# One layer of a hybrid diffusion backbone on 8 cores: single conversions of the weights, a third buffer of normed rows, cached keys behind the first tile

### Which function is being tuned?

```python
def token_mixers(h, ctx_k, ctx_v, rope, p, lam_init):
    proj = h @ p["w_in"]
    u, va, q, k, v, ga, gb = jnp.split(proj, IN_SPLITS, axis=-1)
    a = chunk_gmlp(jax.nn.gelu(u), rmsnorm(jax.nn.gelu(va), p["g_sgu"]), p["w_s"], p["b_s"])
    ...
    if rope is not None:                       # only the latent rows
        q, k = apply_rope(q, cos, sin), apply_rope(k, cos, sin)
    if ctx_k is not None:                      # 512 cached keys and values
        k, v_all = concatenate([ctx_k, k]), concatenate([ctx_v, v])
    o = diff_attention(q, k, v_all, lam)       # 8 heads, two 64-wide maps each
    b = (rmsnorm(o, p["g_subln"]) * (1.0 - lam_init)).reshape(B, T, D_B)
    merged = sigmoid(ga) * (a @ p["w_a"]) + sigmoid(gb) * (b @ p["w_b"])
    return merged @ p["w_o"], k_own, v

def trunk_layer(x, cond, ctx_k, ctx_v, rope, p, lam_init):
    sh1, sc1, g1, sh2, sc2, g2 = split(jax.nn.silu(cond) @ p["w_ada"] + p["b_ada"])
    h = rmsnorm(x, p["g_pre_mix"]) * (1 + sc1) + sh1
    mix, k_own, v_own = token_mixers(h, ctx_k, ctx_v, rope, p, lam_init)
    x = x + g1 * rmsnorm(mix, p["g_post_mix"])
    h = rmsnorm(x, p["g_pre_ffn"]) * (1 + sc2) + sh2
    return x + g2 * rmsnorm(conv_ffn(h, p), p["g_post_ffn"]), k_own, v_own

# D_MODEL 1024, D_FF 2816, 32 prompts of 256 rows (context), 4 latents of 4096 rows
```

### Which lines change?

Four things move. (1) Conversions: `more(count)` issues the next ones from a list; one behind the tiles 1, 3, 5, 6 and 7 of the first stage, two behind the stage, then two before each root of the gating branch in P0's projections (one in later tiles), one per four steps of attention, and one before each root in the merge. A load's semaphore is shared by four conversions. (2) Normed rows get a third buffer in the first stage (in `z`), and the four roots of the next tile's rows are all issued after the second rotary pair, where before two were and two came after the fourth. (3) Cached keys and values are loaded, turned and stored behind the first tile, not ahead of it; small constants that only later stages need are loaded behind the first rows and rotary tables, on a semaphore of their own. (4) The conditioning groups `ada(j + 5)` are issued ahead of a tile, where before four came ahead of the stage and the rest behind tiles.

```diff
@@ semaphores and buffers
-    conv_sem = {k: "conv%d" % (i // 3) for i, k in enumerate(conv_order)}
+    conv_sem = {k: "conv%d" % (i // 4) for i, k in enumerate(conv_order)}
+    CK0 = 2 * NT
+    U3 = 4 + NT * NS1 + NT
+    xnb = [xn[0][:], xn[1][:], z[:, 10240:11264]]
+    def xn_home(u):
+        if u < U3:
+            return xnb[u % 3], max(0, u - 2)
+        return xnb[u % 2], u - 1
@@ pe_program
-        w.wait_ge("cst", 16 * 11)
-        for kt in range(4):
-            trans()
-        w.wait_ge("csl", 2)
-        w.wait_ge("small", 2)
+        w.wait_ge("cst", 64)
+        w.wait_ge("csl", 1)
         for g in range(4):
             ada(g)
...
+            if j == 0:
+                w.wait_ge("csl", 2)
+                for kt in range(4):
+                    trans()
             ada(4 + j)
@@ dve_program
-        normed(("s1", 0, 0))
-        normed(("s1", 0, 1))
+        for s in range(3):
+            normed(("s1", 0, s))
...
                 rope(T)
                 if p == 1:
-                    normed(nx[0])
-                    normed(nx[1])
+                    for s in range(3):
+                        normed(nx[s])
+            normed(nx[3])
             for s in range(NT):
                 evac(hTs[(j + 1) % 2], s, scA, 0, 1 if j + 1 < NS1 else 0, [("p_vt", 8 * j)])
-                if s + 2 < NT:
-                    normed(nx[s + 2])
+            if j == 0:
+                smalls()
+                cached()
@@ pool_program
+        def more(count):
+            for _ in range(min(count, len(left))):
+                convert(left.pop(0))
@@ projections
+                more(2 if t is P0 else 1)
                 root(st[:, c:c + 1], st[:, c + 2:c + 3], 512, 4 * EPS, "rsv")
@@ attention
+                if i % 4 == 3:
+                    more(1)
@@ first stage
         norms(NT)
-        left = list(conv_order)
-        for g in range(4, 8):
-            ada(g)
+        ada(4)
         for j in range(NS1):
+            if j + 5 < 12:
+                ada(j + 5)
             for p in range(4):
                 if p == 0:
                     w.wait_ge("kst%d" % (j % 2), 128 * (j // 2))
                 rope(T, j % 2)
                 if p == 1:
-                    norms(2)
-                if p % 2:
-                    convert(left.pop(0))
-            norms(2)
-            if j < 4:
-                ada(8 + j)
-        for key in left:
-            convert(key)
+                    norms(NT)
+            if j % 2 or j > 5:
+                more(1)
+        more(2)
@@ sp_program
-        for kt in range(4):
-            xload(("ck", kt), ck[kt * 128:(kt + 1) * 128, :], [("xn", n("xn") + 1)])
-            xload(("cv", kt), cv[kt * 128:(kt + 1) * 128, :], [("cvb", kt + 1)])
         pre_load("s1", 0, NT, xs[0:T, :])
...
+        tables(0, T, [])
...
             if j == 0:
+                for kt in range(4):
+                    xload(("ck", kt), ck[kt * 128:(kt + 1) * 128, :], [("xn", n("xn") + 1)])
+                    xload(("cv", kt), cv[kt * 128:(kt + 1) * 128, :], [("cvb", kt + 1)])
+            if j == 1:
                 for g in range(4):
                     w.wait_ge("s1w%d" % g, 16)
                     e.dma_start(out=Wscr[4 + g, :, :], in_=ring[g][:, :]).then_inc(sem["cvk"], 16)
```

More of the change, by code:

```diff
@@ L31 @@
 NSLOT = 4
[L33 to L37, removed]
+SEMS = """aT abd ad0 ad1 ad2 ad3 av bT bo bt car ckst cpA cpB crs csl cst cst2 cvb dng fc1 fc2 fcp fcv fe fl fm fo fpo frc frs fsq fss fth fz1 ga gb
+gfl gm gma gml gp gpd gst h2e halo kld0 kld1 kld2 kld3 kmv kout kst0 kst1 lexp lmul lsum mT ma mb modf mog nks0 nks1 ovc pT p_a p_ada p_dn
+p_e p_g p_ga p_gate p_gb p_kt p_mo p_qk p_s p_u p_v p_vt p_wa p_wb pad pc pm po_u po_v prs pss qmv qrs qss rope0 rope1 rpA rpB rs rsv s1w0
+s1w1 s1w2 s1w3 scab silu small sq_u sq_v ss ssv th_u th_v tr tv uT vc vg vout vp vst0 vst1 wld0 wld1 wld2 wld3 x1 x1st0 x1st1 x1st2 x1st3
+xTa xTd xld0 xld1 xld2 xld3 xn y yo0 yo1 yo2 yo3 z""".split()
 class Walk:
@@ L187, in build_program @@
     nbh = z[:, 8192:9216].rearrange("p (k t) -> p k t", k=8)
-    wsTf = tb[0][:, 0:512].rearrange("p (g q) -> p g q", g=4)
-    lamt = tb[1][:, 0:256].rearrange("p (a b) -> p a b", a=4)
+    wsTf = GF[:, 0:512].rearrange("p (g q) -> p g q", g=4)
+    lamt = GF[:, 512:768].rearrange("p (a b) -> p a b", a=4)
     S = [nc.alloc_psum_tensor("S%d" % i, [128, 1024], F32) for i in range(2)]
@@ L222, in add_x @@
         xuse[key] = (len(xuse) % NSLOT, len(xuse) // NSLOT)
-    for kt in range(4):
-        add_x("ck", kt)
-        add_x("cv", kt)
     for j in range(NS1):
@@ L229, in build_program @@
             add_x("s1", j, s)
+        if j == 1:
+            for kt in range(4):
+                add_x("ck", kt)
+                add_x("cv", kt)
     for s in range(NT):
@@ L243, in build_program, with xn_of @@
             add_x("y", f, s)
+    CK0 = 2 * NT
[5 more added lines that the diff above has]
+        return xnb[u % 2], u - 1
+    def xn_of(k):
+        return (k if k < CK0 else k + 4) + 1
     uend = {}
@@ L321, in trans @@
             for kc in range(8):
-                i = e.transpose(out=PT[b][:, kc, :], in_=xn[u % 2][:, kc * 128:(kc + 1) * 128], identity=ident[:])
+                i = e.transpose(out=PT[b][:, kc, :], in_=xn_home(u)[0][:, kc * 128:(kc + 1) * 128], identity=ident[:])
             i.then_inc(sem["tr"], 1)
@@ L643, in pe_program @@
                     tok(ring[2 + g][:, :].rearrange("p (k n) -> p k n", n=512), s, pb, src).then_inc(sem["p_vt"], 1)
+            if j == 0:
+                w.wait_ge("csl", 2)
+                for kt in range(4):
+                    trans()
             ada(4 + j)
+        w.wait_ge("small", 2)
         rel[7] = ("modf", 4)
@@ L680, in stats @@
             if u >= 4:
-                w.wait_ge("xn", u - 3 + 4)
+                w.wait_ge("xn", xn_of(u - 4))
             square(xb[slot][:], st[:, 4 * (u % 4):4 * (u % 4) + 1], "ss")
@@ L932, in act_program @@
                     w.wait_ge("vst%d" % par, 16 * ((j + 1) // 2))
+                    w.wait_ge("pm", 3)
                     e.activation(out=vloc[par][:, g * 4:(g + 1) * 4, s, 0:128], in_=PB[psb["vt", k]].rearrange("p (h e) -> p h e", h=4),
                                  func=AF.Copy).then_inc(sem["vc"], 1)
+            if j == 0:
+                w.wait_ge("lsum", 2)
+                e.activation(out=lams[:, 2:4], in_=lams[:, 0:2], func=AF.Exp).then_inc(sem["lexp"], 1)
+                n("xT", 4)
+                for kt in range(4):
+                    slot, use = xuse["cv", kt]
+                    w.wait_ge("xld%d" % slot, 16 * (use + 1))
+                    e.activation(out=vloc[0][:, :, kt, 0:128], in_=xb[slot][:, :].rearrange("p (h e) -> p h e", h=8), func=AF.Copy).then_inc(sem["cvb"], 1)
         n("qk", 4 * NS1)
@@ L956, in normed @@
             w.wait_ge("rs", k + 1)
-            if u >= 2:
-                w.wait_ge("tr", u - 1)
+            home, before = xn_home(u)
+            w.wait_ge("tr", before)
             c = 4 * (k % 4)
-            e.tensor_scalar(out=xn[u % 2][:], in0=xb[slot][:], scalar1=st[:, c + 2:c + 3], scalar2=None, op0=ALU.mult).then_inc(sem["xn"], 1)
+            e.tensor_scalar(out=home, in0=xb[slot][:], scalar1=st[:, c + 2:c + 3], scalar2=None, op0=ALU.mult).then_inc(sem["xn"], 1)
         def evac(dst, s, sc, bias, ci, release):
@@ new lines, in dve_program @@
+        w.wait_ge("silu", 1)
+        e.scalar_tensor_tensor(out=cslf[:], in0=cslf[:], scalar=1.0, in1=cv_sb[:], op0=ALU.add, op1=ALU.mult).then_inc(sem["lmul"], 1)
+        w.wait_ge("lmul", 1)
+        e.tensor_scalar(out=csl[:], in0=cslf[:], scalar1=0.5, scalar2=None, op0=ALU.mult).then_inc(sem["csl"], 1)
+        w.wait_ge("pm", 2)
+        for kc in range(8):
+            for ci in range(2):
+                i = e.tensor_scalar(out=crep[:, kc, ci, :], in0=ones_bf[:], scalar1=cslf[:, kc, ci:ci + 1], scalar2=0.5, op0=ALU.mult, op1=ALU.mult)
@@ new lines, in dve_program, with smalls @@
+        i.then_inc(sem["csl"], 1)
+        def smalls():
+            w.wait_ge("cst2", 16 * 7)
+            e.tensor_tensor(out=lamt[:, 0, :], in0=lamt[:, 0, :], in1=lamt[:, 1, :], op=ALU.mult).then_inc(sem["lmul"], 1)
+            e.tensor_tensor(out=lamt[:, 2, :], in0=lamt[:, 2, :], in1=lamt[:, 3, :], op=ALU.mult).then_inc(sem["lmul"], 1)
+            w.wait_ge("lmul", 3)
+            e.reduce_sum(out=lams[:, 0:1], in_=lamt[:, 0, :], axis=AX.X).then_inc(sem["lsum"], 1)
+            e.reduce_sum(out=lams[:, 1:2], in_=lamt[:, 2, :], axis=AX.X).then_inc(sem["lsum"], 1)
+            e.tensor_scalar(out=gsb[:], in0=gsb[:], scalar1=(1.0 - LAM_INIT) * 0.5, scalar2=None, op0=ALU.mult).then_inc(sem["small"], 1)
+            e.tensor_copy(out=wsT[:], in_=wsTf).then_inc(sem["small"], 1)
@@ new lines, in cached, with turned @@
+        def cached():
+            def turned():
+                u = n("xT")
+                kt = u - CK0
+                w.wait_ge("tr", u + 1)
```

(74 more changed lines are left out.)

### What did one profiled run look like?

The page is one execution under the profiler, slowest core; times in us unless marked ns, Lnnn a source line. Parts: engine busy times, 40 slices in busy tenths (PEclk is TensorE's granted clock), DMA queues, the critical chain, the costliest instruction groups (busy, mean ns, idle before and its releaser), DMA issues.

```text
span 3824.9 us, 70469 instructions; the slowest of 8 cores (3789.6 to 3824.9 us)
## 1 busy us (share of the span) xinstructions
PE 2939.3 (77%) x24011; PEld 1547.1 (40%) x24388; DVE 1534.0 (40%) x3778; ACT 1922.7 (50%) x2837; POOL 528.8 (14%) x1084
## 2 busy tenths in 40 slices
PE   1576723678579699988699988698988699987796
PEld 1233301234235455544355543355543355543342
DVE  1233400453641444413544323544314544214764
ACT  1233300223237477864488863577863588752322
POOL 1233300111210200000200000200001111001111
PEclk9788866779587899999899999899999899998998
DMA  8987698424265622325322315223226223124252
GB/s 187 212 166 165 145 112 157 142 105 141 71 218 167 226 68 87 115 82 195 112 95 90 103 70 199 105 95 117 82 74 226 90 88 111 69 108 170 108 184 83
DMA packets 134014, 491.67 MB, mean 129 GB/s; under 512 B 16064, under 2 KB 43200, under 8 KB 106944
## 3 DMA queue, kind: packets, MB, share of 16 engines
q1 hardware_dynamic: 129488, 439.43, 34.4%
q0 software_dynamic: 4176, 47.71, 9.2%
HBM read 468.33 MB, written 88.75 MB: 146 GB/s over the span
## 4 chain that ended last, share of the span: by engine, by line
PE 57%; DVE 11%; issue 10%; DMA 9%; SPq 5%; POOL 4%; ACT 4%; DVEq 1%; POOLq 0%; ACTq 0%
PE B L451 16%; PE S L430 9%; PE B L533 7%; PE S L334 5%; PE B L334 5%; PE B L588 5%; PE S L340 4%; PE B L340 4%; SPq L1798 3%; DMA xb<-xs 2%; DMA ring<-Wscr 2%; POOL st L1406 1%; DMA xb<-ck 1%; PE S L588 1%; POOL st L1404 1%
## 5 line engine op out<-in xcount | busy, mean ns | idle before, releaser
L801 ACT ACTIVATE pTf<-S 128x1024 bf16<-128x1024 f32 (+1 forms) x1328 | 1233.1, 978 | 453.9 <-PE S L430 446.0
L451 PE MATMUL B<-KV,pTf 128*128 128x129 bf16 x10048 | 839.2, 227 | 39.7 <-DVE ov L1118 33.1
L451 PEld LDWEIGHTS B<-KV,pTf 128*128 128x128 bf16 x10048 | 599.9, 100 | 323.1 <-issue 315.8
L430 PE MATMUL S<-qT,KV 64*128 64x256 bf16 (+1 forms) x5312 | 527.3, 279 | 42.6 <-DVE tb L1088 26.3
L533 PE MATMUL B<-h2f,ring 128*128 128x512 bf16 x1578 | 411.8, 385 | 41.5 <-DVE z L1238 25.9
L1404 POOL TENSOR_SCALAR st<-st 128x1 f32<-128x1 f32 x356 | 92.0, 258 | 1924.6 <-DVE ov L1141 1445.7
L334 PE MATMUL B<-hT,ring 128*128 128x512 bf16 (+1 forms) x952 | 210.3, 379 | 170.7 <-DMA ring<-Wscr 141.9
L430 PEld LDWEIGHTS S<-qT,KV 64*128 64x128 bf16 x5312 | 158.4, 95 | 367.9 <-issue 299.5
L588 PE MATMUL B<-ring,z 128*128 128x512 bf16 x796 | 205.9, 389 | 64.6 <-DMA ring<-Wscr 39.5
L1118 DVE COPY ov<-B 128x258 f32<-128x258 f32 x200 | 76.1, 420 | 426.9 <-PE B L451 426.9
L1406 POOL TENSOR_TENSOR st<-st,mhalf 128x1 f32<-128x1 f32 x356 | 218.1, 613 | 53.3 <-POOL st L1404 0.9
(11 more groups left out here) (182 smaller groups left out, 3358.5 us busy)
## 6 DMA issues: line engine op xcount, KB each, us to landing
ring<-Wscr SPq DMA_DIRECT2D x182, 1024.0 KB, 5.8
KV<-Vscr SPq DMA_DIRECT2D x120, 390.0 KB, 4.0
KV<-Kscr SPq DMA_DIRECT2D x120, 384.0 KB, 3.3
xb<-xs SPq DMA_DIRECT2D x66, 512.0 KB, 7.8
Wscr<-w_t POOLq DMA_DIRECT2D x27, 1024.0 KB, 20.0
X1scr<-xb SPq DMA_DIRECT2D x24, 512.0 KB, 8.1
xb<-X1scr SPq DMA_DIRECT2D x24, 512.0 KB, 6.9
Vscr<-KV SPq DMA_DIRECT2D x9, 1040.0 KB, 8.0
```

The source lines that it names most:

```text
L430: j = e.matmul(out=PB[2 * P + mm][:, kt * Tq:(kt + 1) * Tq], lhsT=K[r, c0 + kt * 128:c0 + kt * 128 + 128], rhs=qT[r, h, a * Tq:(a + 1) * T ...
L451: j = e.matmul(out=PB[4 + s][:, mm * 129:(mm + 1) * 129], lhsT=pT[(a0 + i) % 4][:, mm, kt * Tq + s * 128:kt * Tq + s * 128 + 128], rhs=V, ...
L801: e.activation(out=pT[x % 4][:, :, 0:2 * Tq], in_=S[x % 2][:, :].rearrange("p (m c) -> p m c", m=2)[:, :, 0:2 * Tq], func=AF.Exp, scale=0. ...
```

### How fast was the old version?

| what | value |
|---|---|
| median of 3 runs | 3831.61 us (3829.07 to 4165.64) |
| profiled execution, its own time / span | 3826.73 us / 3824.9 us |
| spans of the eight cores | 3789.6 to 3824.9 us |
| TensorE busy (matmul) | 2939.3 us, 77% |
| VectorE, ScalarE, GpSimd busy | 40%, 50%, 14% |
| GpSimd's DMA queue (47 conversions) | 9.2% of the 16 engines' span |
| mean granted TensorE clock | 0.886 |
| chain that ended last | PE 57%, DVE 11%, issue 10%, DMA 9%, SPq 5% |

### Did it help?

The kernel now needs 3.3% less time.

The changed kernel takes 3703.11 us (median of 4 runs, 3700.88 to 3708.4); against the kernel before the ratio is 0.967, with a 95% interval of 0.9647 to 0.9693. On 3831.61 us that is about 126 us, and 3705.2 us, just above the upper end (3705) of the predicted range. Runs in which one half of the chip had a lower clock are left out of every ratio here, which is why the ratio and not the median of before is used.

What follows compares the result with a forecast made beforehand. The prediction took the queue of weight conversions, not an engine, to bound the kernel. It summed 3832 - 140 (stall) - 35 (start) - 50 (tile loop) + 30 (contention) to about 3637 us, range 3575 to 3705.

Steps and rivals of the forecast that it cites:

- stall ahead of the first prompt: Before the prompts' first weights: 123 us waiting for their conversion plus 16 us load; issuing it earlier saves about 140 us.
- start, with the cached keys' return: Kernel start: first rotary step some 45 us earlier, cached keys' work returning some 10 us behind the first tile; 35 us off.
- tile loop: First stage's eight tiles: earlier roots and, with fewer conversions, sooner landing rows save 6 us each, counted as 50 us.
- back, from contention: Prompts' stages: 24 conversions, 190 us of DMA; much fits the first prompt's attention, the rest delays weight loads, costing 30 us.

### Why was the prediction half right?

The main cause is the burst of conversions, as was forecast, but not by the wait that was forecast. The kernel before issued its last 15 weight conversions in one go behind the first stage. They kept the DMA engines at 0.99, and SyncE, which issues its transfers in order, was then 123.1 us in the issue of a single 512 KB store; only behind it did it ask for the first prompt's weights. TensorE stood still for 141.9 us. With the conversions spread over the prompts' stages it stands 22.0 us. With the conversions alone moved the kernel before becomes about 63 us faster (0.968 to 0.9992 of its time) and that stall is 15.4 us; with all else changed and the conversions left as they were it becomes 24 us faster, and the stall stays (150.0 us).

On one core, whose span fell by 129.8 us, the terms of the sum came out like this. The turns of the first, second and eighth tile of the first stage are told by a transpose, at 150.28, 201.94 and 478.15 us before and at 103.89, 165.81 and 411.57 us after; TensorE is done with the stage at 497.8 and 431.6 us. Of the two numbers for contention the first is what is lost from the first prompt's first matmul to its attention, the second from there to the last projection of the second prompt.

| term | forecast | measured |
|---|---|---|
| stall ahead of the first prompt | 140 | 141.9 - 22.0 = 119.9 |
| start, with the cached keys' return | 35 | 201.94 - 165.81 = 36.1 |
| tile loop | 50 | 497.8 - 431.6 - 36.1 = 30.1 |
| back, from contention | -30 | -41.2 - 19.0 = -60.2 |
| the rest | 0 | 3.9 |

The forecast was 195 us. Contention missed by 30 us, the stall and the tile loop by 20 us each, all to the same side.

1. *The start* was right in both parts: the first turn's transposes come 46.4 us earlier (45 forecast), and 10.3 us of it go back behind the first tile (10 forecast).

2. *The stall.* The prediction said that the queue waits 123 us for the conversions of the first prompt's weights, and that the change issues these tiles earlier. This step failed: those four conversions were issued at 138 to 198 us and are issued later in the changed kernel, at 168 to 372 us. The 123 us were the issue of one store while 15 conversions of other weights were in flight; the same store is issued in 3.6 us now, in 0.3 us with the conversions alone moved, and in 130.6 us with all else changed and the burst left. The time went away because the burst did, so that this part of the term came true is luck. The 16 us for the load behind it were taken off too, but the load isn't part of what the conversions cost: the first weight is asked for 7.0 us after TensorE's last work in the stage, behind the stores of the gates, and lands 14.7 us later, so 22 us of stall stay.

3. *The tile loop* was sized at 6 us for eight tiles; it gained 5 us for each of six. The reason given, early roots (GpSimd's, of the rows' mean squares) and sooner landing rows, fits, and the runs show that neither half of the change does it alone: 45.3 us per tile with the conversions alone, 46.6 with all else alone, 41.0 together, 46.0 before. That is why 63 and 24 us apart make 126 together, for the larger part: of the 39 us between, the loop gives about 30.

4. *Contention* was mis-sized by half, the largest miss in the sum, and set in the wrong place: "much fits" into the first prompt's attention, "the rest delays weight loads: 30 us back". The attention did take its share for nothing, but the change puts only one conversion on four of its steps and eight into the first prompt's projections, within 14 us (the prediction had them go singly). There a weight load lands in 33.8 us instead of 6.6, but behind the first load TensorE waits no more than 1.1 us for one. What costs is again SyncE's issue: the eight moves of the keys take 35.0 us to issue instead of 5.5 and land in 40.9 us instead of 5.3, the stores of the new keys and the copy of the values stand behind them, and TensorE waits 52.6 us ahead of the attention instead of 15.5. A weight load is what costs only later: the four conversions of the merge make TensorE wait 17.5 us for the second prompt's weights. The other seven cores show the same two waits, 51.4 to 54.1 us and 12.7 to 18.3 us. With four conversions instead of eight in the projections and none in the merge these waits are 18.0 us and nothing; the kernel is at 0.961 of the one before instead of 0.967, and not lower, since the last eight conversions then make TensorE wait 36 to 45 us in the neighbour tile. With the eight issued behind the gating branch's four roots instead of two ahead of each the first wait is 63.3 us, so it is the transfers in flight and not GpSimd's time.

The Trainium skill, "DMA: Bandwidth & Descriptors", section "Issuing engines are not separate DMA queues", says that transfers started by different engines run on the same DMA engines and interleave. The trace agrees: GpSimd's conversions slow SyncE's moves from 5.3 to 40.9 us.

### What carries over to other kernels?

Before a long piece of a queue on the chain is called a wait for data, look up the line it stands at: here it was the issue of a store, and the data that the loads behind it needed had long landed. Spreading a burst of transfers doesn't make it smaller: look up in the windows by stage where the DMA engines idle while compute is the limit (here the prompts' attention, 0.01 busy), and put the transfers there, not into the stages whose own loads end the waits. When a wait on a transfer is to be removed, subtract only what stood behind the removed work: the load that follows it stays. And two changes to different links of the same loop (here, as it seems, rows landing and roots) may each leave the loop as it was and yet shorten it together.

### What did the runs show of the hardware that was not expected?

SyncE's issue itself is held when the DMA engines are loaded by another queue. With 15 conversions in flight one 512 KB store took 123.1 us to issue, against 3.6 us in the changed kernel. Eight moves of 128 KB take 5.5 us to issue, and 35.0 us with eight conversions in flight: five of them 0.6 us each, then 12.0, 16.1 and 3.6 us. What such an issue waits for no run shows. As SyncE issues in order, the loads and the key stores behind them were held up too. The profile doesn't name this as a wait: it shows the piece under the line of the store, and puts the later wait of TensorE down to the engine at the end of that line (VectorE's copy), not to the transfers.
